# A hybrid decoder trunk on eight cores: one projection's weights kept per layer in a buffer of their own, with one slot fewer in the weight ring

### What is the reference?

```python
# D_MODEL = 1024, BATCH = 8, SEQ = 2048, DEPTH = 2, D_FF = 2816, PLE_DIM = 256
for i in range(DEPTH):
    h = rmsnorm(x, norm_mix_gain[i])
    z = h @ w_in[i]                                   # 1024 x 3072
    ...                                               # RG-LRU, HGRN2 and short convolution on parts of z
    x = x + y @ w_out[i]                              # 1024 x 1024
    x = x + conv_ffn(rmsnorm(x, norm_ffn_gain[i]), ffn_w_up[i], ffn_conv_w[i], ffn_w_down[i])
    gate = jax.nn.sigmoid((x @ ple_w_gate[i]).astype(jnp.float32))
    x = x + (gate * (p[i] @ ple_w_proj[i]).astype(jnp.float32)).astype(dt)   # PLE projection, 256 x 1024
return rmsnorm(x, final_norm_gain)
```

### What does the change do?

The PLE projection's weights get a buffer of their own, `wpp`, and are loaded once per layer, before that layer's first PLE projection, instead of once per tile. The load of the second layer waits until the first layer's last projection is done. To make room for it (both take 4 KB per partition), the weight ring goes from six slots to five. The loads that remain, their order and the matmuls stay as they are. The semaphore `s_pT` now counts 16 for each tile and 16 for each layer, and TensorE's wait follows that.

```diff
-NW = 6
+NW = 5
@@
     wbf = [sb(f"wbf{i}", [128, WSLOT], BF16) for i in range(NW)]
     wgt = sb("wgt", [128, 768], BF16)
+    wpp = sb("wpp", [128, WSLOT], BF16)
@@
-    wpp = a_buf[:, 16:20, :].rearrange("p j t -> p (j t)")
     pT = a_buf[:, 20:22, :]
@@ def PP(t, n):
             if n == 0:
-                e.wait_ge(s_pT, 32 * (t + 1))
-            wv = wpp.rearrange("p (k n) -> p k n", k=2)
+                e.wait_ge(s_pT, 16 * (t + 1) + 16 * (t // NT + 1))
+            wv = wpp[:].rearrange("p (k n) -> p k n", k=2)
@@ def PT(t, s):
             e.dma_start(out=pT, in_=p_d[l][:, tile_slice(t)].rearrange(
                 "(k p) t -> p k t", p=128)).then_inc(s_pT, 16)
-            e.dma_start(out=wpp, in_=w_d[l][128 * GOFF[G_PP]:128 * GOFF[G_PP + 1]].rearrange(
-                "(p n) -> p n", p=128)).then_inc(s_pT, 16)
+            if t % NT == 0:
+                if t > 0:
+                    e.wait_ge(s_fg, FGI[t - 1, "PP", KC - 1])
+                e.dma_start(out=wpp[:], in_=w_d[l][128 * GOFF[G_PP]:128 * GOFF[G_PP + 1]].rearrange(
+                    "(p n) -> p n", p=128)).then_inc(s_pT, 16)
```

### What did one profiled run look like?

One profiled execution on the slowest core, in us unless ns is written; L12 is line 12 of the kernel. 1 busy time (PEld: TensorE's weight loads), 2 busy tenths in 40 slices (PEclk: granted clock), 3 DMA queues, 4 the chain that ended last, 5 costly groups with the idle time before them and its releaser, 6 DMA issues.

```text
span 1782.4 us, 27174 instructions; the slowest of 8 cores (1763.3 to 1782.4 us)
## 1 busy us (share of the span) xinstructions
PE 1659.9 (93%) x9008; PEld 770.9 (43%) x9008; DVE 1271.8 (71%) x2231; ACT 1063.2 (60%) x2021; POOL 260.9 (15%) x486
## 2 busy tenths in 40 slices
PE   5779999999999999999999999999999999799995
PEld 2333444444444444444444444444444444344441
DVE  3286698667966689576995679766886769768933
ACT  3656684557645576466755576555764666655723
POOL 1001111111111111111112111111111111111120
PEclk9879999999999999999999999999999999899997
DMA  9848998999869897699959998598976999888984
GB/s 184 136 83 116 149 141 139 152 153 160 135 94 156 143 160 117 111 158 148 147 92 159 159 154 136 99 153 146 162 114 113 157 151 144 176 132 140 140 152 99
DMA packets 79877, 247.93 MB, mean 139 GB/s; under 512 B 8448, under 2 KB 11136, under 8 KB 79744
## 3 DMA queue, kind: packets, MB, share of 16 engines
q0 software_dynamic: 70432, 229.01, 80.8%
q1 hardware_dynamic: 9312, 17.18, 3.4%
HBM read 466.76 MB, written 8.39 MB: 267 GB/s over the span
## 4 chain that ended last, share of the span: by engine, by line
PE 78%; DMA 8%; DVE 8%; ACT 3%; issue 2%; POOL 0%; SPq 0%; DVEq 0%; POOLq 0%; ACTq 0%
PE ps_accF L346 37%; PE ps_accM L346 23%; PE ps_po L346 19%; DMA sb_wbf<-w 8%; DVE sb_fbuf L804 2%; DVE sb_x_res L804 1%; DVE sb_hyM L804 1%; DVE sb_rU L804 1%; ACT sb_rs L551 1%; DVE sb_x_res L801 0%; DVE sb_Pm L801 0%; DMA sb_x_res<-x 0%; DVE sb_Sbf L801 0%; ACT L551 0%; ACT sb_rC L551 0%
## 5 line engine op out<-in xcount | busy, mean ns | idle before, releaser
L804 DVE SCALAR_TENSOR_TENSOR sb_fbuf<-sb_fbuf,sb_par 128x512 bf16<-128x512 bf16 x704 | 508.8, 749 | 86.9 <-ACT sb_fbuf L551 78.0
L1080 POOL DMA_DIRECT2D sb_wbf<-w x464 | 249.8, 540 | 1462.0 <-PE ps_accM L346 653.5
L346 PE MATMUL ps_accF<-sb_a_buf,sb_wbf 128*128 128x512 bf16 x1920 | 446.5, 388 | 11.1 <-DMA sb_wbf<-w 6.4
L346 PE MATMUL ps_accM<-sb_hyM,sb_wbf 128*128 128x512 bf16 x1344 | 323.4, 393 | 16.6 <-DMA sb_wbf<-w 9.0
L346 PE MATMUL ps_accF<-sb_hyF,sb_wbf 128*128 128x512 bf16 x1408 | 319.1, 380 | 0.3 <-DVE sb_x_res L801 0.3
L346 PE MATMUL ps_po<-sb_hyF,sb_wbf 128*128 128x512 bf16 x1408 | 318.2, 379 | 0.0
L346 PEld LDWEIGHTS ps_accF<-sb_a_buf,sb_wbf 128*128 128x128 bf16 x1920 | 189.4, 100 | 248.0 <-issue 37.3
L346 PEld LDWEIGHTS ps_accM<-sb_hyM,sb_wbf 128*128 128x128 bf16 x1344 | 132.8, 100 | 186.2 <-issue 41.9
L346 PEld LDWEIGHTS ps_accF<-sb_hyF,sb_wbf 128*128 128x128 bf16 x1408 | 137.6, 98 | 166.1 <-issue 2.3
L346 PEld LDWEIGHTS ps_po<-sb_hyF,sb_wbf 128*128 128x128 bf16 x1408 | 137.5, 98 | 164.4
L551 ACT ACTIVATE sb_fbuf<-ps_accF 128x512 bf16<-128x512 f32 x176 | 103.8, 594 | 104.9 <-PE ps_accF L346 104.4
(11 more groups left out here) (124 smaller groups left out, 1701.9 us busy)
## 6 DMA issues: line engine op xcount, KB each, us to landing
sb_wbf<-w POOLq DMA_DIRECT2D x336, 512.0 KB, 9.5
sb_wbf<-w POOLq DMA_DIRECT2D x128, 352.0 KB, 5.7
out<-sb_x_res SPq DMA_DIRECT2D x32, 256.0 KB, 3.8
sb_x_res<-x SPq DMA_DIRECT2D x3, 2048.0 KB, 17.1
sb_a_buf<-w POOLq DMA_DIRECT2D x8, 512.0 KB, 11.9
sb_x_res<-x SPq DMA_DIRECT2D x8, 256.0 KB, 6.6
sb_a_buf<-p POOLq DMA_DIRECT2D x8, 256.0 KB, 8.8
sb_wgt<-w_gates POOLq DMA_DIRECT2D x2, 192.0 KB, 11.3
```

What stands on the lines that cost most here:

```text
L346: return e.matmul(out, lhsT, rhs, start=start, stop=stop, skip_group_check=skip)
L804: return e.scalar_tensor_tensor(out=out, in0=in0, scalar=scalar, in1=in1, op0=op0, op1=op1)
L1080: e.dma_start(out=wbf[sl][:, 0:n], in_=src).then_inc(s_wld[sl], 16)
```

### What were the times without the change?

| | us |
|---|---|
| median of 3 runs (1782.2 to 1785.56) | 1783.9 |
| the profiled execution's own time | 1783.43 |
| span of its slowest core (the eight: 1763.3 to 1782.4) | 1782.4 |
| TensorE (PE) busy, 93% of the span | 1659.9 |
| VectorE (DVE) busy, 71% | 1271.8 |
| ScalarE (ACT) busy, 60% | 1063.2 |
| GpSimd (POOL) busy, 15% | 260.9 |
| the weight loads' DMA queue, share of the 16 DMA engines | 80.8% |

### What happened to the run time?

Change in run time: +0.33%.

The changed kernel took 1790.0 us (median of nine executions) against 1783.4 us for the kernel before, interleaved on the same chip: ratio 1.0033, 95% interval [1.0018, 1.0048]. A second comparison gave 1.0036 [1.0024, 1.0049]. So the change makes the kernel slower by about 6 us, where 16 us were forecast.

The account below looks back on a forecast made before the run. TensorE was taken to bound most of a tile, tight where down- and input-projection steps alternate. There +21 us, behind PT's loads even (perhaps +3), last tile about 3.5 us gained: +17 us net, 1800 us, range 1777 to 1824 us.

Parts of the forecast that it names:

- The largest term: Where down-projection and input-projection steps alternate: a late load costs about 3 us in seven tiles, +21 us.
- the sum: Whole kernel: +21 us where down- and input-projection steps alternate, about 3.5 us gained in the last tile, +17 us net.
- The up-projection has no new waits: Up-projection: loads land 9.5 us after issue, five slots leave 13.8 us, so no new waits are expected.
- The first held slot: Alternating down- and input-projection steps: GpSimd gets stuck one load earlier, costing about 3 us in seven tiles, +21 us.
- the second place: Late load behind PT's loads: without wpp it lands about 3.6 us earlier in six of eight tiles, so comes out even.
- the first place: First late load per tile, where down- and input-projection steps alternate: nothing offsets the lost slot, about 3 us in seven tiles.
- Perhaps 3 us in the two tiles that still load wpp: Late load behind PT's loads, in the two tiles still loading wpp: perhaps +3 us.
- The last tile gains 3.5 us: Last tile: its PG load sits behind wpp, its 5.4 us wait is the longest; gains about 3.5 us.
- The way to the other side: Ring waits: loads had slack enough, removed transfers cut most of 18.2 us; at best 12 us less, 1772 us; faster 0.2.

### Why was the prediction wrong?

The forecast was 1800 us, slower; the kernel took 1790.0 us against 1783.4 us, slower by 0.33% [0.18%, 0.48%]. The direction held, and so did the picture of GpSimd standing behind a held slot; but the loss was put at the wrong place. The largest term was four to five times too large, and the place that does cost the time stood outside the sum. That the direction came out right is therefore in part luck: of the terms in the sum, the first measured some 4.5 us and the last some -3.5 us, which leaves about 1 us.

**The main cause.** The time is lost in the two tiles that still load `wpp`, 12.3 us, and 4.6 us come back at the end. At the hand-over from one tile's PLE to the next tile's input projection, GpSimd stands behind one ring slot for about 9 us and then issues a burst, and TensorE needs one load of that burst 15 us after it opens ("periods" below run from one tile's mixer norm to the next one's; `wpp` is still loaded in the second and the sixth). A ring of five puts one more 512 KB load into the queue ahead of it; the change takes the 512 KB of `wpp` out of the same place in six of eight tiles. With five slots alone the kernel took 1810.6 us against 1781.0 us, and all periods lost 3 to 6 us; with the `wpp` loads alone cut to one per layer (and six slots) it took about 1767.3 us in two runs, and the waits at the hand-over fell from 5.7 to 1.1 us. In the changed kernel the two cancel where `wpp` is no longer loaded (those periods differ by -1.0, +0.4 and +0.2 us), the two periods that still load it lose 6.0 and 6.3 us, and the last stretch, with three tiles' MLPs, wins 4.6 us. With 0.6 us less at the start that adds up to 6.6 us over the four longest cores. With the two remaining loads moved into the up-projection those periods came back to within 1 us of before (5.4 us less in each, and 5.1 and 2.8 us less in a repeat); the median fell by 6.0 us, though with intervals that still overlap.

**The up-projection has no new waits.** Right. Between 165 and 255 us no core of the changed kernel waits for the ring. The forecast set a lead of four slots against the landing time, 13.8 us against 9.5 us. The slack is not wide: with one `wpp` load more in the middle of that stretch two of eight cores waited, up to 1.76 us.

**The first held slot costs about 3 us in seven tiles, 21 us in all.** This term failed; it was the largest of the sum. The place is real: waits on the ring in the stretch where down-projection and input-projection steps alternate rise from 2.7 to 7.2 us. That is 4.5 us, not 21, and it falls off from tile to tile (+1.7, +1.5, +0.8, +0.2, +0.3, +0.1 us). The first tile shows it. GpSimd stands there for 14 us, and the two loads that come late delay TensorE by 0.47 and 1.31 us:

```profile
303.01 1.59 POOL L1080 DMA_DIRECT2D sb_wbf<-w  x3 [14.09 <-PE ps_accM L346]
...
312.03 2.54 PE L346 MATMUL ps_accF<-sb_a_buf,sb_wbf 128*128 128x512 bf16 x10 [0.47 <-DMA sb_wbf<-w]
...
315.88 1.46 PE L346 MATMUL ps_accM<-sb_hyM,sb_wbf 128*128 128x512 bf16 x6 [1.31 <-DMA sb_wbf<-w]
```

In exchange a wait of 1.09 us that the slowest core of the kernel before has at 324.26 us is gone, and one of 1.27 us at 337.46 us is new. The forecast counted the whole service time of a load, 2.4 to 3.6 us, as a wait in every tile, without subtracting the slack that the load had before. On core 5 of the kernel before, whose trace it was read from, four of the seven tiles show no wait at this place to begin with, which should have said that there was slack.

**At the second place, the missing wpp pays back the lost slot.** More than that. With the extra ring load but without `wpp` the awaited load comes 15.2 us after the burst opens, needed after 15.0 us; before, it came after 17.1 us. Over the three middle tiles the hand-over wins 2.3 us of waits, and 1.6 us more because the 16 matmuls behind one of them run at full clock again; this pays for the 2.5 us that the first place costs there, and so these tiles come out even.

**Perhaps 3 us in the two tiles that still load wpp.** This term failed too, and it carries the loss; it was mentioned beside the sum and not added. With all that changes in them, the periods of the two tiles take 6.0 and 6.3 us more, 12.3 us in all. At the hand-over itself, in the mean of the four longest cores, the waits grow by 2.2 and 2.9 us and the 16 matmuls behind them by 1.6 and 2.4 us: 9.1 us, three times the forecast, of which 4.0 us are clock; 2.0 us more are new waits at the first place. On the two slowest cores, one of each kernel, the load of the sixth period comes 19.0 us after the burst opens instead of 17.1 us, and TensorE waits 3.87 us instead of 2.07 us. After the shorter wait the granted clock is 1.00, which is the 2.4 GHz level. After the longer one it is 0.63 over 8 us, a mean of the two levels 2.4 and 1.2 GHz, and 16 matmuls take 6.50 us instead of 3.61 us, 2.9 us more. The forecast took the clock in "only roughly", in effect at nothing. By the Trainium skill, "TensorE: Matmul & The Clock Gate", section "Part 1: The HAM clock gate", the array's clock depends on how busy TensorE has recently been, and idling brings it down to half; the trace agrees, with 1.00 against 0.63.

**The last tile gains 3.5 us.** Right. The waits on the ring at the very end, the last of them ahead of the final gate projections, were 4.6 us in the mean of the four longest cores and are now 1.3 us, 3.3 us less. One of them before, and one of the changed kernel:

```profile
1746.93 12.39 PE L346 MATMUL ps_accF<-sb_a_buf,sb_wbf 128*128 128x512 bf16 x48 [5.41 <-DMA sb_wbf<-w]
```

```profile
1753.62 10.52 PE L346 MATMUL ps_accF<-sb_a_buf,sb_wbf 128*128 128x512 bf16 x47 [0.38 <-DMA sb_wbf<-w]
```

The matmuls behind the shorter wait are quicker too, 10.52 us instead of 12.39 us (1.3 us less in the mean of the four cores), which the forecast had left out.

**The way to the other side.** It put the best case at 12 us less. With six slots and `wpp` once a layer the kernel gained about 14 us (two runs), so the worth of the transfers by themselves was seen about rightly. The slot by itself cost 29.6 us; together they cost about 6 us, not the 16 us of adding the two. That fits the deadline: with six slots only some 14 us of waits on the ring were there to be won, with five there were 31 us. That the forecast's 16 us equal this sum is chance: they were added up from other terms.

**The sum.** By stretches, the forecast had 3 us in each of seven tiles and -3.5 us at the very end, and the "perhaps 3 us" was not even in it. The three middle tiles were to cost 9 us and cost -0.4 us; the last stretch, with three tiles, was to cost 9 - 3.5 = 5.5 us and won 4.6 us, of which the last wait explains the most; the first tile of each layer was to cost 3 us and cost 6 us. The forecast thus gave to every tile what only two of them paid, because it took the first place for the unpaid one and the hand-over for settled. In the runs the first place costs little, and the hand-over is paid back only where `wpp` is gone. About 1 us of what the two periods lose is in none of the waits and matmuls counted here, and stays unexplained.

### What carries over to other kernels?

A slot of a weight ring isn't priced by steady state, where the lead may well suffice, but at the places where the issuing engine stands behind one held slot and then issues a burst. There, measure from the opening of the burst to the landing of the load that is waited for, and to the moment at which it is needed: only what passes this deadline costs, and a ring load more ahead of it and a side transfer more both push the landing back (here by 1.9 and 3.8 us). Two such changes don't add up. A one-off transfer that must remain is best issued in a stretch that has slack, which changes neither traffic nor buffers; here this took back 6 us of a loss of 6.8 us by the medians, with intervals that overlap, and cost waits of up to 1.76 us where it was put.

### What did the runs show of the hardware that was not expected?

The price of a wait isn't linear in its length, because the granted clock can fall after it. Matmuls of the changed kernel's core 4 behind three waits at the hand-over (start us, us of the 16 matmuls, and in brackets the wait ahead of them):

```profile
348.86 5.30 PE L346 MATMUL ps_accM<-sb_hyM,sb_wbf 128*128 128x512 bf16 x16 [2.61 <-DMA sb_wbf<-w]
...
1190.05 6.50 PE L346 MATMUL ps_accM<-sb_hyM,sb_wbf 128*128 128x512 bf16 x16 [3.87 <-DMA sb_wbf<-w]
...
1401.49 3.61 PE L346 MATMUL ps_accM<-sb_hyM,sb_wbf 128*128 128x512 bf16 x16 [1.57 <-DMA sb_wbf<-w]
```

Behind 1.57 us of wait the 16 matmuls take 3.61 us, behind 2.61 us 5.30 us, and behind 3.87 us 6.50 us. The traces of all kernels measured here agree: all 143 groups of 16 that were read behind a wait of 1.92 us or less took 3.6 us, and 85 of the 94 behind a wait of 2.02 to 5.43 us took 4.9 to 6.6 us. It isn't a fixed function of the wait either: the other nine took 3.6 us, one of them behind 3.54 us.

The cores run unevenly in pairs: in every pair (0 and 1, 2 and 3, 4 and 5, 6 and 7) one core is longer than the other, by 10.6 to 13.3 us in the kernel before. Spans and granted clock of its cores:

```profile
core 0: 1767.7 us, clock 0.968
core 1: 1778.6 us, clock 0.966
core 2: 1769.4 us, clock 0.971
core 3: 1780.0 us, clock 0.969
```

In the changed kernel the pairs are 1769.2 and 1786.1, 1783.3 and 1770.2, 1787.2 and 1770.5, 1777.3 and 1787.2 us. The metric takes the slowest core, so it takes the slower one of a pair, and a delay of the ring shows there first: at the hand-over the four longer cores of the kernel before wait 5.7 us in all, the four shorter ones 0.2 us, and the change made the second period 6.0 us longer on the former, 3.2 us on the latter. By the Trainium skill, "HBM Reference", section "Specifications (TRN2)", two cores share a domain's bandwidth; the uneven spans would fit that, but no run here tested it.
